# GpSimd's share of the splits and products moved to VectorE, in a hybrid convolution, linear-attention and FFN block

**Profiler page.** One profiled execution on the slowest core, in us unless ns is written; L12 is line 12 of the kernel. 1 busy time (PEld: TensorE's weight loads), 2 busy tenths in 40 slices (PEclk: granted clock), 3 DMA queues, 4 the chain that ended last, 5 costly groups with the idle time before them and its releaser, 6 DMA issues.

```text
span 535.6 us, 9731 instructions; the slowest of 8 cores (529.9 to 535.6 us)
## 1 busy us (share of the span) xinstructions
PE 451.1 (84%) x2962; PEld 407.7 (76%) x2962; DVE 419.9 (78%) x588; ACT 274.5 (51%) x471; POOL 125.5 (23%) x75
## 2 busy tenths in 40 slices
PE   0726996887698998797979798899999999999991
PEld 0425996866587888687878667899999999999990
DVE  0788899996889699999997466778677875876537
ACT  1335675805366567666564755734535354443514
POOL 0095756900212221313251233200000000000003
PEclk9999998979869699999999899999999999999997
DMA  7999766544186466554342582399868967886302
GB/s 218 307 323 342 252 184 218 176 138 148 69 270 220 125 208 207 178 169 153 125 120 65 191 319 95 110 300 324 289 197 304 295 231 257 283 281 198 120 0 78
DMA packets 30147, 108.31 MB, mean 202 GB/s; under 512 B 3457, under 2 KB 4114, under 8 KB 29842
## 3 DMA queue, kind: packets, MB, share of 16 engines
q1 hardware_dynamic: 29106, 104.04, 59.9%
q10 hardware_dynamic: 992, 3.67, 2.2%
HBM read 106.64 MB, written 1.05 MB: 201 GB/s over the span
## 4 chain that ended last, share of the span: by engine, by line
PE 54%; issue 17%; DVE 15%; ACT 8%; POOL 2%; DMA 2%; ACTq 1%; DVEq 1%; POOLq 0%; SPq 0%
PE bank L1716 22%; PE bank L1365 8%; PE bank L1367 7%; PE bank L1366 7%; DVE conv L1138 3%; POOL xo_sb L532 2%; DMA xo_sb<-xo 2%; PE bank L1541 2%; PE bank L1375 2%; DVE lo L897 1%; DVE pacc L1062 1%; PE bank L1628 1%; DVE e_ka L1182 1%; ACT hi L588 1%; PE bank L1451 1%
## 5 line engine op out<-in xcount | busy, mean ns | idle before, releaser
L897 DVE TENSOR_TENSOR lo<-raw,hi 128x1024 fp32r<-128x1024 f32 x99 | 122.1, 1252 | 56.2 <-ACT hi L588 56.2
L588 ACT ACTIVATE hi<-raw 128x1024 fp32r<-128x1024 f32 x123 | 126.6, 1048 | 47.1 <-PE bank L1367 47.1
L1716 PE MATMUL bank<-h_hi,hi 128*128 128x256 f32 x352 | 98.5, 280 | 2.2 <-DVE h_lo L1290 1.7
L1716 PE MATMUL bank<-h_hi,lo 128*128 128x256 f32 x352 | 97.9, 278 | 0.0
L1716 PE MATMUL bank<-h_lo,hi 128*128 128x256 f32 x352 | 97.9, 278 | 0.0
L524 POOL TENSOR_TENSOR lo<-raw,hi 128x1024 fp32r<-128x1024 f32 x24 | 64.9, 2718 | 56.1 <-ACT hi L588 56.0
L1716 PEld LDWEIGHTS bank<-h_hi,hi 128*128 128x128 f32 x352 | 66.1, 188 | 3.8 <-issue 2.7
L1716 PEld LDWEIGHTS bank<-h_lo,hi 128*128 128x128 f32 x352 | 66.6, 189 | 0.9
L1716 PEld LDWEIGHTS bank<-h_hi,lo 128*128 128x128 f32 x352 | 66.1, 188 | 0.0
L1062 DVE SCALAR_TENSOR_TENSOR pacc<-ada_sb,cact,pacc 128x1024 f32<-128x1024 f32 x42 | 57.8, 1376 | 7.9 <-DMA ada_sb<-ada 6.4
L1138 DVE SCALAR_TENSOR_TENSOR conv<-u,vecs_sb,conv 128x256 f32<-128x256 f32 x120 | 58.4, 536 | 0.0
(11 more groups left out here) (232 smaller groups left out, 1031.5 us busy)
## 6 DMA issues: line engine op xcount, KB each, us to landing
ada_sb<-ada SPq DMA_DIRECT2D x48, 512.0 KB, 5.5
raw<-wfi SPq DMA_DIRECT2D x44, 512.0 KB, 5.4
raw<-wfo SPq DMA_DIRECT2D x22, 512.0 KB, 5.5
raw<-win SPq DMA_DIRECT2D x21, 512.0 KB, 5.7
ada<-ada SPq DMA_DIRECT2D x16, 512.0 KB, 6.7
raw<-xt SPq DMA_DIRECT2D x14, 512.0 KB, 3.9
raw<-xn SPq DMA_DIRECT2D x14, 512.0 KB, 4.5
raw<-wout SPq DMA_DIRECT2D x8, 512.0 KB, 3.9
```

The lines of the kernel that those rows point to most:

```text
L588: act.activation(hi[:, n % SPLIT], raw[:, n % RAW], ACT.Copy).then_inc(split_hi, 1)
L897: dve.tensor_tensor(lo[:, n % SPLIT], raw[:, n % RAW], hi[:, n % SPLIT].bitcast(F32), ALU.subtract).then_inc(split_lo_v, 1)
L1716: ins = pe.matmul(bank[f % 3][:, o:o + OWN], w_part[:, s, c], h_part[:, k], start=o == k == n == 0, stop=k == KD - 1 and n == 2, skip_grou ...
```

**Starting point.**

| what | before |
|---|---|
| times of three runs | 536.41, 542.64, 559.98 us |
| profiled execution, its own time | 537.18 us |
| its span, slowest core | 535.6 us (cores 529.9 to 535.6) |
| PE busy | 451.1 us (84%) |
| DVE busy | 419.9 us (78%) |
| ACT busy | 274.5 us (51%) |
| GpSimd (POOL) busy | 125.5 us (23%) |
| chain that ended last | PE 54%, issue 17%, DVE 15%, ACT 8%, POOL 2%, DMA 2% |

**Reference program.**

```python
mod = (silu(c) @ w_ada[l] + b_ada[l])[:, None, :]
sh1, sc1, gt1, sh2, sc2, gt2 = jnp.split(mod, 6, axis=-1)
h = rms_norm(x, g_mix[l]) * (1.0 + sc1) + sh1
cv, cg, q, k, v, og, a_low = jnp.split(h @ w_in[l], split_pts, axis=-1)   # 512 512 256 256 512 512 16
u = causal_depthwise_conv(cv * sigmoid(cg), conv_w[l], conv_b[l])
y_conv = silu(layer_norm(u, ln_g[l], ln_b[l]))
log_a = log_sigmoid(a_low @ w_a2[l] + b_a2[l]) / 16
o = gla_chunked(q * 64 ** -0.5, k, v, log_a)      # S_t = diag(exp(log_a_t)) S_(t-1) + k_t^T v_t ; o_t = q_t S_t
y_gla = rms_norm(o, gla_norm_g[l]) * silu(og)
x = x + gt1 * (concat([y_conv, y_gla]) @ w_out[l])
h = rms_norm(x, g_ffn[l]) * (1.0 + sc2) + sh2
gate, up = jnp.split(h @ w_ffn_in[l], 2, axis=-1)  # 2816 each
x = x + gt2 * ((silu(gate) * up) @ w_ffn_out[l])
return rms_norm(x, g_final) * (1.0 + scf) + shf
```

**Patch.** All of GpSimd's second halves, the own-x product, `la_lo` and `e_ksum` move to VectorE; the two factors of the own x become one operation there, and ScalarE's eight products by `gain1` go. GpSimd keeps the zeroing of `qd`, `st` and `ql`, the product `qd`, four second halves of the FFN's input and three products at the end.

```diff
-BY_POOL = set(FIRST[1:] + GATES[2:] + WOUT[1::2] + ["ga0", "up0"])
@@ gpsimd
-            for k in range(KD):
-                xr_p.done(pool.tensor_tensor(xo[:, k], xo[:, k], xrs[:], ALU.mult), f"xr{k}")
...
-                    pool.tensor_tensor(la_lo[:, j % 2], e_la[:, j % 2], la_hi[:, j % 2].bitcast(F32), ALU.subtract).then_inc(ep_gl, 1)
...
-                    pool.tensor_tensor(e_ksum[:], e_ksum[:], e_dec[:, j % 2], ALU.add).then_inc(es_p, 1)
@@ scalar
-                h_a.done(act.activation(xo[:, k], xo[:, k], ACT.Copy, scale=mods["gain1"][:, k:k + 1]), f"gain{k}")
@@ vector
             def second_part(name):
-                if name in BY_POOL:
-                    return
...
+                    gain_v.wait(dve, "gain1")
+                    xn_a.wait(dve, "rstd")
+                    for j in range(KD):
+                        xr_v.done(dve.scalar_tensor_tensor(xo[:, j], xo[:, j], mods["gain1"][:, j:j + 1], xrs[:],
+                                                           ALU.mult, ALU.mult), f"xr{j}")
...
+                if k == 1:
+                    second_part(STREAM[1])
+            second_part(STREAM[2])
...
+                if 1 <= i <= PT:
+                    dve.wait_ge(e_gh, i)
...
+                    dve.tensor_tensor(la_lo[:, j % 2], e_la[:, j % 2], la_hi[:, j % 2].bitcast(F32), ALU.subtract).then_inc(ev_gl, 1)
...
+                elif i == PT + 1:
+                    second_part("og2")
+                    second_part("og3")
...
+                    dve.tensor_tensor(e_ksum[:], e_ksum[:], e_dec[:, j % 2], ALU.add).then_inc(es_v, 1)
...
             second_part("wo0")
+            second_part("wo1")
...
             second_part("wo2")
             conv_norm(2)
+            second_part("wo3")
             second_part("wo4")
...
-                if n == 1:
-                    second_part("wo6")
+                second_part(f"wo{5 + n}")
...
+            second_part("wo7")
             second_part("ga0")
             second_part("up0")
```

More of the change, by code:

```diff
@@ L348, in build_program @@
         out_done = sem("out_done")
-        split_hi, split_lo_v, split_lo_p, used = (sem(n) for n in ("split_hi", "split_lo_v", "split_lo_p", "used"))
+        split_hi, split_lo, used = (sem(n) for n in ("split_hi", "split_lo", "used"))
         set_v = Line(sem("set_v"), ["ones", "eps", "aT"] + [f"mask{l}" for l in range(len(LEVELS) + 1)] + ["eaT", "ksum"])
@@ L361, in build_program @@
         xn_p = Line(sem("xn_p"), [f"ss{q}" for q in range(4)])
-        xr_p = Line(sem("xr_p"), [f"xr{k}" for k in range(KD)])
+        xr_v = Line(sem("xr_v"), [f"xr{k}" for k in range(KD)])
         h_v = Line(sem("h_v"), [f"lo{k}" for k in range(KD)])
-        h_a = Line(sem("h_a"), [f"{s}{k}" for s in ("gain", "hi") for k in range(KD)])
+        h_a = Line(sem("h_a"), [f"hi{k}" for k in range(KD)])
         wk_a = Line(sem("wk_a"), [f"hi{k}" for k in range(KD)])
@@ L389, in build_program @@
         ev_g = Line(sem("ev_g"), ["min", "la"])
-        es_p = sem("es_ksum")
+        es_v = sem("es_ksum")
         ev_ka = sem("ev_ka")
         ev_k = sem("ev_k")
-        ev_lo, ep_gl = sem("ev_kdlo"), sem("ep_gatelo")
+        ev_lo, ev_gl = sem("ev_kdlo"), sem("ev_gatelo")
         CONV_STEPS = [1, 2, 5, 3]
@@ L436, in split @@
         def split(engine, name):
-            if name in BY_POOL:
-                engine.wait_ge(split_lo_p, [n for n in STREAM if n in BY_POOL].index(name) + 1)
-            else:
-                engine.wait_ge(split_lo_v, [n for n in STREAM if n not in BY_POOL].index(name) + 1)
+            engine.wait_ge(split_lo, PLACE[name] + 1)
         def through(engine, name):
@@ L518, in _ @@
         def _(pool):
-            def second_part(name):
-                if name not in BY_POOL:
-                    return
[L522 to L525, removed]
             zero_p.done(pool.memset(qd[:], 0.0), "qd")
-            xn_a.wait(pool, "rstd")
-            for k in range(KD):
-                xr_p.done(pool.tensor_tensor(xo[:, k], xo[:, k], xrs[:], ALU.mult), f"xr{k}")
@@ L533, in _ @@
             xn_p.wait(pool, "ss3")
             zero_p.done(pool.memset(st[:], 0.0), "st")
[L535 to L552, removed]
-                    pool.tensor_tensor(la_lo[:, j % 2], e_la[:, j % 2], la_hi[:, j % 2].bitcast(F32), ALU.subtract).then_inc(ep_gl, 1)
[L554 to L565, removed]
-                    pool.tensor_tensor(e_ksum[:], e_ksum[:], e_dec[:, j % 2], ALU.add).then_inc(es_p, 1)
-                if i >= PT - 1:
-                    second_part(f"og{i - PT + 1}")
@@ L569, in _ @@
-            for name in GATES[CT - 1:] + WOUT + FFN[:2]:
-                second_part(name)
+            m0_p.wait(pool, f"sh1-{KD // 2 - 1}")
+            zero_p.done(pool.memset(ql[:], 0.0), "ql")
+            gl_p.wait(pool, "diag1")
+            gl_a.wait(pool, "ecum")
+            qd_p.done(pool.tensor_tensor(qd[:], qd[:], g_ecum[:].rearrange("p (a o t) -> p a o t", a=A, o=1)
+                                         .to_broadcast([P, A, 2, C]), ALU.mult), "qd")
             for k in range(1, KD, 2):
@@ L609, in own_first_part @@
                 gain_v.wait(act, f"sh1-{k // 2}")
-                h_a.wait(act, f"gain{k}")
+                xr_v.wait(act, f"xr{k}")
                 h_a.done(act.activation(h_hi[:, k], xo[:, k], ACT.Identity, bias=mods["m_sh1"][:, k:k + 1]), f"hi{k}")
@@ L624, in _ @@
             xn_a.done(act.activation(xrs[:], xrs[:], ACT.Exp, scale=-0.5), "rstd")
-            gain_v.wait(act, "gain1")
-            for k in range(KD):
-                xr_p.wait(act, f"xr{k}")
-                h_a.done(act.activation(xo[:, k], xo[:, k], ACT.Copy, scale=mods["gain1"][:, k:k + 1]), f"gain{k}")
             first_part(STREAM[0])
@@ L782, in _ @@
                         act.wait_ge(ev_lo, j - 1)
-                        act.wait_ge(es_p, j - 1)
+                        act.wait_ge(es_v, j - 1)
                     act.activation(e_dec[:, j % 2], bank[2][:, 0:DK], ACT.Exp).then_inc(e_e, 1)
@@ L897, in second_part @@
                 dve.tensor_tensor(lo[:, n % SPLIT], raw[:, n % RAW], hi[:, n % SPLIT].bitcast(F32),
-                                  ALU.subtract).then_inc(split_lo_v, 1)
+                                  ALU.subtract).then_inc(split_lo, 1)
             set_v.done(dve.memset(ones[:], 1.0), "ones")
@@ L1151, in earlier_gate @@
                 if i >= 2:
-                    dve.wait_ge(ep_gl, i - 1)
+                    dve.wait_ge(ev_gl, i - 1)
                 e_g.wait(dve, "abs", i)
@@ L1187, in _ @@
                     own_diagonal()
+                if 1 <= i <= PT:
+                    dve.wait_ge(e_gh, i)
+                    ev_g.wait(dve, "la", j)
+                    if j >= 2:
+                        dve.wait_ge(ep_r, j)
+                    dve.tensor_tensor(la_lo[:, j % 2], e_la[:, j % 2], la_hi[:, j % 2].bitcast(F32), ALU.subtract).then_inc(ev_gl, 1)
                 if i == PT - 1:
@@ L1211, in _ @@
                                              ALU.mult, ALU.subtract).then_inc(ev_lo, 1)
+                    if j:
+                        dve.wait_ge(es_v, j)
+                    else:
+                        set_v.wait(dve, "ksum")
+                    dve.tensor_tensor(e_ksum[:], e_ksum[:], e_dec[:, j % 2], ALU.add).then_inc(es_v, 1)
                 if i == PT - 2:
@@ L1504, in earlier_decays @@
             def earlier_decays(i):
-                pe.wait_ge(ep_gl, i + 1)
+                pe.wait_ge(ev_gl, i + 1)
                 if i:
@@ L1596, in _ @@
                 if i == PT + 1:
-                    pe.wait_ge(es_p, PT)
+                    pe.wait_ge(es_v, PT)
                     pe.wait_ge(e_e, PT)
```

**After the run.** Run time went up by 2.3%.

| timing | changed kernel | kernel before | ratio, 95% interval |
|---|---|---|---|
| first | 550.94 us (550.47 to 551.45) | 551.31 us (536.41 to 560.93) | 1.0233 [1.0169, 1.0298] |
| second, same two kernels | 532.88 us | 536.73 us | 0.9924 [0.9910, 0.9937] |
| third, same two kernels | 532.53 us | 536.76 us | 0.9921 [0.9897, 0.9944] |

The account below looks back on a forecast made before the run. The prediction took VectorE's in-order queue to set the pace until about 125 us and TensorE from 340 us. Its terms, 9 + 2 - 2 + 2 = 11 us off 537 us, gave 526 us, range 517 to 535.

Parts of the forecast that it names:

- hardly anything changes from 340 us on: FFN, from 340 us on: TensorE sets the pace and the change alters hardly anything; no gain or loss counted.
- The mechanism of the first stage: Before about 125 us: VectorE stands while GpSimd writes second halves; two products take 5.14 us instead of 0.86 us.
- Second halves of the first weights: Before about 125 us: 16 halves move to VectorE, whose standing goes; of 13 us gained, 9 us off the path.
- Own x in one operation: At the start: VectorE's replacements delay the shift sums, but the halves of h no longer stand; 2 us off.
- Two operations more in a tile: Tiles of earlier rows: two small operations cost a little more than about half a microsecond of standing; 2 us on, 14 tiles.
- Between the tiles and the FFN: Stage between tiles and FFN: the added halves and the vanished standing together give 2 us off.
- The rival named for a slower end: Before the two bursts: VectorE itself stands for ScalarE's first halves, giving about 549 us; chance 0.07 for slower by over 2%.

**Why the forecast of 526 us was wrong.**

**The measured 551 us.** The ratio of 1.0233 is TensorE's granted clock in the FFN, not the work that was moved. In the profiled run of that timing six of eight cores had 0.81 there, where the kernel before had 1.00, and the FFN of core 0 took 201.9 instead of 181.7 us, with the same instructions; up to the FFN this run was as fast as the changed kernel was in the next timing (329.3 us in the median of the cores). The other two cores had 0.81 in the tiles and 1.00 in the FFN, and ended at 531.7 and 531.9 us. 0.81 is neither of the clock's two levels (1.2 and 2.4 GHz would read 0.5 and 1.0). The step of the forecast that failed is its sentence that hardly anything changes from 340 us on: it had no term for the clock. With nothing changed the kernel took 532.9 and 532.5 us in two later timings, at 0.9924 and 0.9921 of the kernel before, and its FFN 181.2 us. Why the clock was lower in the first timing stays open, and so does whether the change makes it likelier: 6 of 15 runs of the changed kernel were long, and 4 of 30 of the kernel before.
**At equal clock: 4 us faster instead of 11.** The mechanism of the first stage was right. The two later terms were mis-sized, and one term was no gain of its own.

- *Second halves of the first weights, forecast 9 us off.* Right. VectorE operations with two inputs in SBUF stood while GpSimd wrote halves: beside five halves in 14.42 us a pair of products took 5.14 us that takes 0.86 us alone. After the change the first tile of earlier rows starts 9.8 us earlier, though VectorE has 20 us of halves more to write. With these halves alone put back on GpSimd the first tile was 10.6 us later than in the changed kernel, and the kernel 1.7% slower. The forecast took its bound of some 8 us from TensorE's wait for the convolution's input, which only one of the eight cores has; on the others TensorE waits 7.8 to 8.6 us for the last half in VectorE's queue, so the size holds and the name of the wait does not. The Trainium skill's page "SBUF — State Buffer", in its part on the two separate sides, has the standing as a lock: a VectorE operation with two SBUF inputs and a GpSimd operation that reads SBUF take turns for whole instructions. The trace agrees: single products of 0.43 us take about 2.5 us beside GpSimd's halves, the shortest of which take 2.4 us.
- *Own x in one operation, forecast 2 us off.* Nothing by itself. The forecast had VectorE's replacements of GpSimd's products delay the shift sums (sums of the modulation on VectorE), and the second halves of h, which come behind, gain more than that because they no longer stand. Both showed: in the median of the cores the first of these halves starts 2.2 us later (42.2 against 40.0 us) and the last 2.6 us earlier (47.2 against 49.8). But the gain comes from the halves of the first weights: with these left on GpSimd and own x moved, the last half of h starts 1.9 us later than before the change (51.7 us), and the first tile 0.8 us later. So the 9.8 us above stand against 9 + 2 of the forecast.
- *Two operations more in a tile, forecast 2 us on over 14 tiles.* 4.9 us. The forecast set about half a microsecond of standing against two operations that cost a little more, 0.14 us a tile. In the tile that was read the standing gave back 0.55 us and the operations cost 0.67 us, so that much was right; but VectorE now also waits for ScalarE's first half, which puts its next operation off by 0.33 us, and the tile rose by 0.45 us, from 9.05 to 9.50. Between 135 and 250 us each core has 11 or 12 such waits, 2.8 to 3.3 us in all, against 2 to 4 of 0.8 to 1.4 us before. The forecast had no term for them. With the two operations alone back on GpSimd the tile is 9.04 us, the stage 125.8 instead of 131.3 us, and the kernel 0.7% faster than the changed one.
- *Between the tiles and the FFN, forecast 2 us off.* 0.8 us on. From the last tile to the attention's state 2.9 us went. The traces show vanished standing there, though no run isolates it: beside two GpSimd halves in 5.05 us three convolution steps took 3.89 us and one `e_lo` 2.56 us (core 7 of the kernel before), and in the changed kernel they take 1.27 and 0.48 us, while VectorE's two halves take 2.36 us (core 1). From the state to the FFN 3.7 us came: the second half of the last w_out block, whose first half is ready at 303.7 us on one core, stood in VectorE's queue until 310.8 us, and TensorE waited 2.2 to 2.4 us for it on every core. With that one half on GpSimd the stage is 2.8 us shorter, which leaves 0.9 us without a cause shown, and the kernel takes 530.87 us, 0.988 of the time before. The forecast counted what the added halves take, not where they stand in the queue.

Together 9.8 - 4.9 - 0.8 = 4.1 us, against 3.9 us between the medians of the second timing (536.73 and 532.88). The rival named for a slower end, VectorE standing for ScalarE's first halves in the first stage, did not show: VectorE had no idle time before its halves there. That its 549 us lie near the first 551 us is chance, since those come from the clock in the FFN.

**What to carry to other kernels.**

Work given to GpSimd is not free for VectorE: where both read SBUF, look for VectorE operations that take several times their usual length beside GpSimd's, and count that standing as GpSimd's price. Here 16 halves were cheaper on VectorE, though it was the busier engine (78% of the span against 23%). Small work whose standing costs less than doing it on VectorE, such as the two operations of a tile (0.55 us of standing against 0.67 us of work), may stay on GpSimd, and so may a piece that an in-order queue would reach too late. Before a difference is explained, compare the granted clock of the same stage in both traces, and time again where it differs.

**What the runs showed of the hardware that was not expected.**

- In the run of 551 us a granted clock of 0.81 lasted for 150 us and more, with TensorE busy throughout (313 products in 50 us instead of 359). The cores of one die had it at different places of their own time: cores 0 and 1 in the FFN, from about 336 to 490 us, cores 2 and 3 from about 100 to 310 us. With the halves of the first weights back on GpSimd, cores 0 and 1 had 0.81 in the FFN, and cores 2 and 3 had 1.00 there and a mean clock of 0.951 and 0.948, as on the other die.
- All eight cores ran the FFN at 1.00 in the profiled runs of the second and third timing, and the times of nine of these 11 runs agree with that. The Trainium skill's page "TensorE: Matmul & The Clock Gate", in Part 1 on the HAM clock gate, advises to budget 13/16 of the clock, on the default power profile, for sustained dense products on all cores; here the measured FFN of 181.2 us at 1.00 decides.
- GpSimd's operations are held up as well. In the kernel with only the halves of the first weights on it, its half took 2.4 us at the least and 4.2 us at the most (median 2.55). In the kernel before, `la_lo` takes 0.73 us at the least and 1.74 us in most tiles; in the tile that was read it starts at 223.35 us, 0.05 us after a VectorE half of 1.21 us.
